# First attention: one maximum per map, the maps added on GpSimd, and the head sums read from PSUM

### Which function is being tuned?

```python
lam = exp(sum(q1 * k1)) - exp(sum(q2 * k2)) + lam_init
s = q_m @ k_m.T * DH ** -0.5            # two maps m, 512 queries x 768 keys, per head
p = softmax(s_0) - lam * softmax(s_1)
o = p @ v                               # 128 values per head
ao = rms_norm(o, subln_g) * (1 - lam_init)
y = concatenate([fo, ao], -1) * silu(gate)
x = x + gate_row * (y @ w_out)
```

### What was edited?

A maximum is taken for each map, and the first exponential waits only for the first map's. The probabilities are scaled by sum0: map 0 stays as the exponential left it, map 1 is multiplied by lam * sum0 / sum1 and added to it, both on POOL, where DVE did the addition and POOL scaled map 0. The factor is taken back by the norm: POOL builds diagonals of sum0 squared, and DVE adds 128 * eps times these to the squares before the sum over channels. Square and gate read the head's output from PSUM with no copy first. The copy of the transposed second half comes behind the exponentials on ACT. The weight groups go two pairs a step for four steps and one for eight. The fold of the modulation rows goes from the end to step 14. The first output group's split is done in halves at POOL's steps 10 and 13, and the first two output groups' matmuls are cut up between the last steps.

```diff
+        ADA_PAIRS = (2, 2, 2, 2, 1, 1, 1, 1, 1, 1, 1, 1)
+
+        def sum0(u):
+            return tiny[:, 32 + u:33 + u]
...
                 if seg == "even_out":
+                    pool.wait_ge(s_lam, 4)
                     for u in range(16):
-                        p = pbuf(u)[:, 0:KEYS]
+                        p0, p1 = pbuf(u)[:, 0:KEYS], pbuf(u)[:, KEYS:2 * KEYS]
+                        inverse, weight = tiny[:, 24 + u % 2:25 + u % 2], tiny[:, 28 + u % 2:29 + u % 2]
+                        if u in (10, 13):
+                            split_half(g0, n0, (u - 10) // 3, 1)
                         pool.wait_ge(at["r"], u + 1)
-                        pool.tensor_scalar(p, p, tiny[:, 24 + 2 * (u % 2):25 + 2 * (u % 2)], 1.0, ALU.mult, ALU.mult)\
-                            .then_inc(at["p0"], 1)
-                    for i in range(groups):
+                        pool.tensor_scalar(weight, inverse, sum0(u), tiny[:, 6:7], ALU.mult, ALU.mult)\
+                            .then_inc(at["c"], 1)
+                        pool.wait_ge(at["c"], u + 1)
+                        pool.tensor_scalar(p1, p1, weight, 1.0, ALU.mult, ALU.mult).then_inc(at["p0"], 1)
+                        pool.wait_ge(at["p0"], u + 1)
+                        pool.tensor_tensor(p0, p0, p1, ALU.add).then_inc(at["p"], 1)
+                        for h in ([u // 4 - 1] if u % 4 == 1 and u >= 5 else [3] if u == 15 else []):
+                            if h >= 1:
+                                pool.wait_ge(at["oad"], h)
+                            for t in range(4):
+                                pool.tensor_scalar(tb[:, 6, t * P:(t + 1) * P], ident, sum0(4 * h + t),
+                                                   sum0(4 * h + t), ALU.mult, ALU.mult).then_inc(at["dg"], 1)
+                    for i in range(1, groups):
...
             def out_sums_a(h):
-                pe.wait_ge(at["osq"], h + 1)
+                pe.wait_ge(at["oad"], h + 1)
                 pe.wait_ge(at["lo"], min(8 * h + 13, 32))
                 pe.matmul(pb[:, 2, :], ones, nb[:, 1, :], start=True, stop=True).then_inc(at["oss"], 1)
-            def even_out_half(m, k0):
-
-                rhs = YA
-                for k in range(k0, k0 + 4):
+            def even_out_part(m, k0, k1):
+
+                if k0 == 0:
+                    if m >= 4:
+                        bank_free(TILE0["even_out"] + m)
+                    arrived(SPL0["even_out"] + m)
+                for k in range(k0, k1):
+                    pe.wait_ge(at["ylo"], k + 1)
                     for i, (a, b) in enumerate(PASSES):
                         n = SPL0["even_out"] + m
-                        mm = pe.matmul(pb[:, 4 + m % 4, :], W[a][:, n % SPLIT, k * P:(k + 1) * P], rhs[b][:, k, :],
+                        mm = pe.matmul(pb[:, 4 + m % 4, :], W[a][:, n % SPLIT, k * P:(k + 1) * P], YA[b][:, k, :],
                                        start=(k == 0 and i == 0), stop=(k == KT - 1 and i == 2))
-                if k0:
+                if k1 == KT:
                     mm.then_inc(s_group, 1)
...
+                if u == 17:
+                    pe.wait_ge(at["e"], 32)
+                    even_out_part(0, 0, 4)
                 if 2 <= u < 18:
                     if u >= 9 and u % 4 == 1:
                         pe.wait_ge(at["oln"], (u - 9) // 4 + 1)
                     turn_a(u - 2)
                 if u == 0:
-                    pe.wait_ge(s_ev, TILE0["even_out"])
+                    pe.wait_ge(s_ev, TILE0["even_out"] - 3)
                     pe.wait_ge(s_cwin, 1)
-                if u < 16:
-                    ada_pair(u)
+                if u < len(ADA_PAIRS):
+                    for i in range(ADA_PAIRS[u]):
+                        ada_pair(sum(ADA_PAIRS[:u]) + i)
+                if u == 18:
+                    even_out_part(0, 4, 6)
                 if 4 <= u < 20:
                     values_a((u - 4) // 2, u % 2)
+                if u == 14:
+                    pe.wait_ge(s_row, 2)
+                    pe.wait_ge(s_fold, 1)
+                    fold_rows(tb[:, 7, :], 0)
+                if u == 19:
+                    even_out_part(0, 6, 7)
                 if u >= 8 and u % 4 == 0:
                     if u == 20:
-                        pe.wait_ge(s_row, 2)
-                        pe.wait_ge(s_fold, 1)
-                        fold_rows(tb[:, 7, :], 3)
-                        pe.wait_ge(at["e"], 32)
-                        for m in range(2):
-                            arrived(SPL0["even_out"] + m)
-                        pe.wait_ge(at["ylo"], 4)
-                        even_out_half(0, 0)
+                        even_out_part(1, 0, 1)
                     out_sums_a((u - 8) // 4)
-            even_out_half(1, 0)
-            for k in range(4, KT):
-                pe.wait_ge(at["ylo"], k + 1)
-            even_out_half(0, 4)
-            even_out_half(1, 4)
+            even_out_part(1, 1, 3)
+            even_out_part(0, 7, KT)
+            even_out_part(1, 3, KT)
             for m in range(2, 8):
-                if m >= 4:
-                    bank_free(TILE0["even_out"] + m)
-                arrived(SPL0["even_out"] + m)
-                even_out_half(m, 0)
-                even_out_half(m, 4)
+                even_out_part(m, 0, KT)
...
+            def turned_hi(v, half):
+
+                act.wait_ge(at["t"], 2 * v + half + 1)
+                act.activation(PTA[v // 2 % 2][0][:, 3 * half:3 * half + 3, (v % 2) * P:(v % 2) * P + P],
+                               pb[:, 2 + half, 0:3 * P].rearrange("p (a b) -> p a b", a=3),
+                               ACT.Copy).then_inc(at["hi"], 1)
             for u in range(23):
-                if u == 17:
+                if u == 13:
                     act.wait_ge(s_ada, COUNT["ada0"] + COUNT["ada1"])
                     act.activation(tb[:, 7, :], pb[:, 0, :], ACT.Copy).then_inc(s_row, 1)
                 if u >= 8 and u % 4 == 0 and u < 21:
                     h = (u - 8) // 4
-                    act.wait_ge(at["ob"], h + 1)
-                    act.activation(nb[:, 1, :], nb[:, 0, :], ACT.Square).then_inc(at["osq"], 1)
+                    act.wait_ge(at["o"], 2 * h + 2)
+                    act.activation(nb[:, 1, :], pb[:, 1, :], ACT.Square).then_inc(at["osq"], 1)
                 if u >= 9 and u % 4 == 1:
                     h = (u - 9) // 4
                     act.wait_ge(at["oss"], h + 1)
-                    act.activation(nb[:, 2, :], pb[:, 2, :], ACT.Ln, scale=1.0 / P, bias=eps_col)\
-                        .then_inc(at["oln"], 1)
+                    act.activation(nb[:, 2, :], pb[:, 2, :], ACT.Ln, scale=1.0 / P).then_inc(at["oln"], 1)
                     act.wait_ge(at["oln"], h + 1)
                     act.activation(nb[:, 3, :], nb[:, 2, :], ACT.Exp, scale=-0.5).then_inc(at["ors"], 1)
                 if u >= 10 and u % 4 == 2:
@@ -1123,24 +1146,24 @@
                     act.wait_ge(at["y"], h + 1)
                     act.activation(YA[0][:, 4 + h, :], nb[:, 4, :], ACT.Copy).then_inc(at["yhi"], 1)
                 if 2 <= u < 18:
-                    v = u - 2
-                    if v % 2 == 0 and v >= 4:
-                        act.wait_ge(at["o"], v // 2 - 1)
-                    for half in range(2):
-                        act.wait_ge(at["t"], 2 * v + half + 1)
-                        act.activation(PTA[v // 2 % 2][0][:, 3 * half:3 * half + 3, (v % 2) * P:(v % 2) * P + P],
-                                       pb[:, 2 + half, 0:3 * P].rearrange("p (a b) -> p a b", a=3),
-                                       ACT.Copy).then_inc(at["hi"], 1)
+                    if u % 2 == 0 and u >= 6:
+                        act.wait_ge(at["o"], u // 2 - 2)
+                    turned_hi(u - 2, 0)
                 if u < 16:
-                    act.wait_ge(at["mx"], u + 1)
                     if u >= 2:
                         act.wait_ge(at["t"], 2 * (u - 2) + 2)
                     for m in range(2):
+                        act.wait_ge(at["mx"], 2 * u + m + 1)
                         act.activation(pbuf(u)[:, m * KEYS:(m + 1) * KEYS],
                                        pb[:, 4 + 2 * m:6 + 2 * m, :].rearrange("p a b -> p (a b)")[:, 0:KEYS],
                                        ACT.Exp, bias=tiny[:, 16 + 2 * (u % 2) + m:17 + 2 * (u % 2) + m],
-                                       accum_out=tiny[:, 20 + 2 * (u % 2) + m:21 + 2 * (u % 2) + m])\
+                                       accum_out=sum0(u) if m == 0 else tiny[:, 20 + u % 2:21 + u % 2])\
                             .then_inc(at["e"], 1)
+                if 2 <= u < 18:
+                    turned_hi(u - 2, 1)
+                if u == 0:
+                    act.wait_ge(s_lam, 2)
+                    act.activation(tiny[:, 4:6], tiny[:, 2:4], ACT.Exp).then_inc(s_lam, 1)
...
+            def gated(h):
+
+                dve.wait_ge(at["osq"], h + 1)
+                dve.wait_ge(at["ylo"], 4 + h)
```

(106 more changed lines are left out.)

### Where does the old version spend its time?

How to read it: one execution, slowest core, us unless ns; L and a number is a source line. 1 busy time by engine, 2 the same in 40 slices (tenths; PEclk the granted TensorE clock), 3 DMA queues, 4 the chain that set the end, 5 groups by cost and what they waited for, 6 DMA issues and landing times.

```text
span 2612.3 us, 32547 instructions
## 1 busy us (share of the span) xinstructions
PE 2511.1 (96%) x11718; PEld 2014.3 (77%) x11718; DVE 1112.6 (43%) x1475; ACT 617.7 (24%) x1164; POOL 1591.1 (61%) x1376
## 2 busy tenths in 40 slices
PE   7999788999999998999999999999998998999998
PEld 2777466888888886778888888888887787888886
DVE  4333765446333214586433323333213675533312
ACT  3221532111211102273211101111002564211100
POOL 1523135666666675555666676666776764666675
PEclk8999899999999999999999999999999998999999
DMA  6411442233332332201332333333333221333332
GB/s 232 139 35 57 173 155 75 96 96 97 97 96 96 97 104 81 68 9 49 107 96 96 97 105 104 97 96 96 98 105 100 83 67 41 97 96 96 96 105 80
DMA packets 68929, 249.07 MB, mean 95 GB/s; under 512 B 7536, under 2 KB 10096, under 8 KB 68208
## 3 DMA queue, kind: packets, MB, share of 16 engines
q1 hardware_dynamic: 63936, 232.81, 28.0%
q10 hardware_dynamic: 4912, 15.16, 1.6%
HBM read 245.85 MB, written 2.10 MB: 95 GB/s over the span
## 4 chain that ended last, share of the span: by engine, by line
PE 91%; DVE 5%; ACT 2%; issue 1%; POOL 1%; DMA 1%; SPq 0%; ACTq 0%; DVEq 0%; POOLq 0%
PE pb L445 71%; PE pb L951 3%; PE pb L894 2%; PE pb L679 1%; PE pb L832 1%; PE pb L619 1%; PE pb L937 1%; PE pb L486 1%; DVE tiny L1527 1%; PE pb L592 1%; PE pb L550 1%; PE pb L814 1%; DVE ar L1405 1%; PE pb L798 1%; PE pb L922 1%
## 5 line engine op out<-in xcount | busy, mean ns | idle before, releaser
L445 PE MATMUL pb<-ar,w_hi 128*128 128x512 f32 x5472 | 1699.0, 392 | 10.1 <-DVE ar L1402 5.0
L445 PEld LDWEIGHTS pb<-ar,w_hi 128*128 128x128 f32 x5472 | 1025.6, 188 | 240.2 <-issue 14.2
L445 PE MATMUL pb<-ar,w_lo 128*128 128x512 f32 x2736 | 1066.6, 390 | 0.0
L324 POOL TENSOR_TENSOR w_lo<-raw,w_hi 128x1024 fp32r<-128x1024 f32 x395 | 984.7, 2493 | 33.0
L445 PEld LDWEIGHTS pb<-ar,w_lo 128*128 128x128 f32 x2736 | 514.7, 188 | 108.1
L320 POOL TENSOR_TENSOR still<-still 128x1 f32<-128x1 f32 x395 | 79.7, 202 | 819.1 <-PE pb L445 596.5
L321 POOL TENSOR_SCALAR w_hi<-raw 128x1024 fp32r<-128x1024 f32 x395 | 422.0, 1068 | 0.0
L1664 DVE TENSOR_TENSOR tb<-pb,nb 128x512 f32<-128x512 f32 x88 | 60.9, 692 | 400.8 <-PE pb L445 400.8
L1585 DVE SCALAR_TENSOR_TENSOR x<-pb,x 128x512 f32<-128x512 f32 x48 | 36.5, 759 | 379.6 <-PE pb L445 377.4
L1670 DVE TENSOR_TENSOR ar<-tb,ar 128x512 f32 x88 | 154.8, 1759 | 92.4 <-ACT ar L1197 92.4
L1197 ACT ACTIVATE ar<-tb 128x512 f32 x88 | 55.7, 633 | 512.9 <-DVE tb L1667 512.9
(11 more groups left out here) (209 smaller groups left out, 2290.3 us busy)
## 6 DMA issues: line engine op xcount, KB each, us to landing
raw<-wstream SPq DMA_DIRECT2D x444, 512.0 KB, 3.5
x<-xt ACTq DMA_DIRECT2D x2, 2048.0 KB, 9.1
tb<-dft ACTq DMA_DIRECT2D x1, 2048.0 KB, 10.3
out<-x ACTq DMA_DIRECT2D x8, 256.0 KB, 2.2
rt<-nbias ACTq DMA_DIRECT2D x4, 384.0 KB, 3.2
nb<-nbias ACTq DMA_DIRECT2D x4, 384.0 KB, 3.3
tb<-ctxt ACTq DMA_DIRECT2D x1, 1024.0 KB, 13.4
rt<-rope ACTq DMA_DIRECT2D x1, 1024.0 KB, 5.0
```

The costliest lines, as they stand in the source:

```text
L324: pool.tensor_tensor(w_lo[:, n % SPLIT, :], raw[:, j, :], w_hi[:, n % SPLIT, :].bitcast(F32), ALU.subtract).then_inc(s_split, 1)
L445: mm = pe.matmul(pb[:, bank, :], W[a][:, n % SPLIT, k * P:(k + 1) * P], rhs(b, k0 + k), start=(first and k == 0 and i == 0), stop=(last an ...
```

### How long did it take before?

| what | value |
|---|---|
| time, median of 3 runs (lowest to highest) | 2612.46 us (2610.63 to 2613.07) |
| profiled execution: time, span | 2614.07 us, 2612.3 us |
| busy share of the span: PE, PEld, DVE, ACT, POOL | 96%, 77%, 43%, 24%, 61% |
| first scores of the attention start / last end | 264.3 us / 347.3 us |
| output product starts / its last matmul starts | 364.7 us / 412.4 us |
| 300 to 310 us: PE, DVE, ACT, POOL busy | 8.55, 8.55, 5.49, 1.98 us |

### Faster or slower?

The kernel needs nearly the same time, 0.22% less.

The changed kernel takes 2608.33 us (median of 20 runs) where the kernel before takes 2614.53 us (median of 20). The ratio is 0.9978, with a 95% interval of 0.9971 to 0.9984: faster by about 5.8 us, a little under half of what was forecast. The profiled execution of the changed kernel has a span of 2607.2 us, against 2612.3 us.

The account below looks back on a forecast made before the run. The prediction took the first attention's three-engine loop, then a latency chain behind the last scores, as the bound. Savings of 6 (loop), 1 (start) and 5.5 us (tail) sum to 12.5 us: 2600 us, range 2592 to 2609.

Parts of the forecast that it names:

- The loop's period: First attention, a unit's loop over three engines: about 5.1 us falls to about 4.5, 9 us less over 15 units.
- The start: Before the first maximum: VectorE takes three of its six value residuals ahead of it, not all, saving 1 us.
- The tail: Behind the last scores: first output group split early, third group starts about 27 us after them, not 32.6; 5.5 us less.
- 3 us off for units with a head's sums, and for transfers: Attention units: allowance for later VectorE, block landings and the first half split holding POOL back; 9 us becomes 6.
- Its latency fits before the transposes two units on: POOL's scaling, weight and add in the units: about 3.2 us a unit, inside 4.5 us, so no wait was expected.
- The way to a slower kernel: POOL becomes the loop: add over 4 us, units about 6 us, 10 us lost, half given back; chance of slower 0.08.

### Why was the prediction half right?

**The main cause of the outcome.** The kernel is 5.8 us faster because the stretch from the 16th maximum to the third output group became 5.05 us shorter, with the first output group split early, while in the 16 units the shorter loop and the new waits cancelled out. Undone one at a time, two parts of the change show what they are worth. The shorter loop (a maximum per map) is worth 5.8 us: with one maximum for both maps put back alone, the time was that of the kernel before (ratio 1.000, 0.9991 to 1.0010). The early split of the first output group is worth about 9 us by the times: without it alone, the kernel was slower than before (ratio 1.0013, 1.0002 to 1.0025). PE stood 5.3 us at the output product, its next twelve matmuls took 5.46 us in place of 2.79, and the tail grew by 8.0 us while the units lost only 1.8. That leaves some 3 us of the 9 without a cause. Against these gains stand the waits that the change made in the units: the 16 units took 80.41 us, before 80.02. The added map on POOL, the pairs' doubling against one pair a step, and the squares and gate read from PSUM were never undone alone, so what each is worth is not known.

**The loop's period: right in size, by another chain.** The forecast was 4.5 us in place of 5.1, from transposes of 1.1, exponentials of 1.9 and scores of 1.4. The steady units came every 4.3 to 4.5 us (maxima at 292.55, 297.03, 301.49 and 305.82), and 4.45 is used below. But the six transposes took 0.87 us, and in the second and third of these periods the exponentials started on the maximum (0.96 us) and not on them. In the first two the chain went from the exponentials (1.87) through ACT's copy of the second transposed half, moved behind them by the change, to DVE's residuals and reciprocal and then the maximum; in the third it went through the scores. The second, with its gaps, is 4.46 us. PE was busy 19.5 us of 20 between 290 and 310 us, so its own work is as long, as was said. That a chain which mostly did not bind summed to the right number is in part luck.

**The start: right in kind.** With three of the six value residuals ahead of the first maximum, not six, it started 3.74 us after the value products ended (263.33 to 267.07) where it was 5.27 us (262.35 to 267.62): 1.5 us, forecast 1. Only 0.55 us of it shows, since the unchanged stage ahead ended 1.0 us later in that execution.

**The tail: right.** Forecast 5.5 us less, measured 5.05 (32.23 to 27.18 us).

**The step that failed** is the one that took "3 us off for units with a head's sums, and for transfers" from 9 us and left 6. It was mis-sized. The 16 units would take 15 x 4.45 = 66.8 us. They took 80.4, so the waits on top were 13.7 us, where the kernel before had 3.3 over its 15 x 5.11 = 76.7 (maxima at 295.18, 300.28, 305.39 and 310.51). The clean periods did save 9.9 us, and the new waits took 10.4 where 3 were allowed. The 13.7 us are, from the starts of the maxima:

- 7.7 us in the first four periods (25.48 against 4 x 4.45). Two pairs a step ask for 2 MB a unit, 2 MB in 4.45 us being 470 GB/s, and in 274 to 280 us the transfers ran at 363 GB/s with the DMA engines 96% busy (the row below). With the pairs spread over the steps these periods took 18.2 us. Of those 7.3 us some 2.1 are PE's own work on two pairs that moved away, and the rest is the waiting for blocks. The forecast knew the order and a landing time of 3.5 us a block, and never multiplied bytes by units. By the Trainium skill, "DMA: Bandwidth & Descriptors", section Specifications, HBM gives one core some 358 GB/s. The trace's 363 is near that, but in 285 to 290 us it shows 386 GB/s, so here the figure was no ceiling.
- 3.8 us before the 14th maximum (8.25 us). POOL waited 1.0 us for the block, split for 2.1 us, and the added map of unit 10 was late; PE stood 2.8 us.
- 1.9 us at a head's boundary (6.33 us before the tenth maximum), where PE waits 1.1 us for DVE to finish before the sum of squares, and 0.3 us in all the others.

```profile
274.00:280.00 6.00, 4.37 (x26) 1.45 (x23) 0.30 (x2) 0.94 (x3) 4.12 (x4) 1.00 0.96 363
```

The row gives the stretch and its length; the busy us of PE, PEld, DVE, ACT and POOL; then the granted clock, the DMA share and GB/s.

**"Its latency fits before the transposes two units on": wrong.** The size was right, 0.33 + 0.93 + 1.82 = 3.1 us a unit for a forecast of 3.2. The sum left out what else was put on POOL in the same steps: four diagonals of 0.5 us each a head and two half splits of 2.1 us. PE waited twice for the map, 5.1 us in all. Doing the two half splits at POOL's steps 12 and 14 instead of 10 and 13 took one wait away (16th maximum 2.5 us earlier) and made the other 4.3 us long; the kernel was no faster (ratio 0.9985, 0.9976 to 0.9995, against 0.9978). By the Trainium skill, "GPSIMD Engine Reference", section Engine selection, an elementwise operation with two inputs is about twice as slow on GpSimd as on VectorE. The traces come near that: 1.82 us on POOL for 768 columns, and 1.01 us for the instruction with which DVE scaled and added the maps before.

**The way to a slower kernel** was an add above 4 us on POOL. It was never near: 1.80 to 1.84 us.

Undoing the costliest new wait gave little in the end. With the pairs spread over the steps the fifth maximum was 7.3 us earlier, but the kernel only about 3 us faster than the changed one, not clear of noise (ratio 0.9966, 0.9956 to 0.9976). PE had more work in the later steps, and POOL's split still waited for the same block, 3.6 us in place of 1.0.

### What carries over to other kernels?

When work moves to fill holes, check its supply too: bytes a step over the step's length, against the rate at which the profile shows the DMA engines full. When work moves to an idle engine, add up everything put there in each step, the occasional parts too, and compare with the deadline of what is waited for, not with the period. A stage's gain is read at its end: here 2 to 7 us won inside the units were mostly taken back before the output product.

### What was not expected of the hardware?

The granted clock of the early units rose with the change. In 264 to 290 us it was 0.77 before and 0.93 after, with PE busy 17.49 and 20.39 of 26 us. The windows, with the changed kernel second:

```profile
264.00:290.00 26.00, 17.49 (x105) 8.96 (x106) 17.56 (x33) 12.43 (x27) 4.38 (x4) 0.77 0.44 156
```

```profile
264.00:290.00 26.00, 20.39 (x120) 7.21 (x120) 14.88 (x30) 13.39 (x29) 9.82 (x10) 0.93 0.71 256
```

With the pairs spread it was 1.00. That is not the pairs' order alone, as the kernel without the early split has the order of the changed one and also shows 1.00 there. The late wait for POOL costs more than its length. In PE's timeline of the changed kernel, right behind the 2.81 us, the values' nine matmuls take 1.60 us, the two of the sum of squares 1.91 and the twelve of the scores 1.77, against 1.33, 1.10 and 1.32 elsewhere:

```profile
332.85 0.87 PE L669 MATMUL pb<-mat,tb 128*128 128x128 f32 x6 [2.81 <-POOL tb L393]
333.48 1.60 PE L680 MATMUL pb<-ar 128*128 128x256 f32 x9
334.88 1.91 PE L689 MATMUL pb<-nb,mat 128*128 128x512 f32 x2
336.71 1.77 PE L654 MATMUL pb<-ar 64*128 64x512 f32 x12
```

The mean granted clock of 330 to 340 us was 0.83, a third of the stretch at the lower level of 1.2 GHz. These matmuls alone give about 1.5 us on top of the wait. Such a wait did not always have that price: with the half splits two steps later PE stood 2.29 us for DVE, until 333.77 us, and the clock of 330 to 340 us was 1.00.
